# Mixing the last expert pair in three column parts, and the next layer's first norm by half tiles

## The diff under test

- The last pair of each layer does its down projection in three column parts (512, 256, 256), each split and mixed by itself; the last part is written to `M0` instead of the second bank of `slotp[1]`. The counting of `y_half` and `y_lo_ready` follows, and the second-last pair waits for the `ys_lo` of the pair ahead of it before it writes `M0`.
- The adds to `xs` behind it are done by halves of a tile, in the order tile by tile before the next layer, and half by half before the stores.
- Layer 1's first norm takes its squares by half tiles, each half as soon as it is added. The square root's table is loaded inside the last pair.
- Between the layers, the low part of the first piece of weights is formed by GpSimd; the high and low parts of pieces 2 and 3 come later in the order of ScalarE and VectorE; the second half of tile 1's transposes moves between the first projection's matmuls.
- The output is stored in four half tiles instead of two tiles.

The diff, without signal declarations and lines that only rename a wait:

```diff
@@ -281,6 +281,7 @@
         posf = small[:, 42:44]
+        ss_left = small[:, 94:96]
...
@@ -353,10 +357,21 @@
+        def wait_low(eng, l, i):
+            ready, n = (first_lo, 1) if i == 0 else (lo_ready, i)
+            eng.wait_ge(ready.sem, ready.at(l, n))
...
             return 16 * (l * MIX_USES[slot] + k - (slot == 0))
+        def y_parts(odd, late):
+            if late and odd:
+                return ((0, 512, slotp[1][:, 0:512]), (512, 768, slotp[1][:, 512:768]), (768, D, M0[:, 0:256]))
+            return ((0, 512, slotp[1][:, 0:512]), (512, D, slotp[1][:, 512:D]))
...
@@ -505,11 +522,17 @@
-            for t in range(NT):
-                sp.wait_ge(x_add[t], start + BASE)
-                settle(sp)
-                sp.dma_start(out.rearrange("b (t p) d -> p (b t) d", p=P)[:, t, :], xs[:, t, :]).then_inc(x_out, 16)
-            sp.wait_ge(x_out, 16 * NT)
+            out_tiles = out.rearrange("b (t p) d -> p (b t) d", p=P)
+            for half in range(2):
+                for t in range(NT):
+                    if half == 0:
+                        sp.wait_ge(x_half[t], DEPTH)
+                    else:
+                        sp.wait_ge(x_add[t], start + BASE)
+                    settle(sp)
+                    cols = slice(half * 512, (half + 1) * 512)
+                    sp.dma_start(out_tiles[:, t, cols], xs[:, t, cols]).then_inc(x_out, 16)
+            sp.wait_ge(x_out, 16 * 2 * NT)
...
@@ -558,11 +582,13 @@
                                 if t == 1:
+                                    if l:
+                                        norm1_transposes(1, (1,))
...
                             for n in range(2 * half, 2 * half + 2):
-                                pe.wait_ge(lo_ready.sem, lo_ready.at(l, n + 1))
+                                wait_low(pe, l, n)
...
@@ -648,13 +674,13 @@
                 else:
-                    keep_busy(3)
+                    keep_busy(6)
...
                 keep_busy(1)
-                norm1_transposes(1)
+                norm1_transposes(1, (0,) if l else (0, 1))
...
@@ -934,7 +960,7 @@
                     if t == 0:
-                        pe.wait_ge(y_lo_ready, 2 * n)
+                        pe.wait_ge(y_lo_ready, 3 * n + Y_BASE)
...
@@ -944,6 +970,21 @@
+                def last_mix(n, quads):
+                    pe.wait_ge(selT_sb, quads)
+                    pe.wait_ge(x_add[1], n)
+                    for i, (a, b) in enumerate(((0, 512), (512, 768), (768, 1024))):
+                        pe.wait_ge(y_lo_ready, 3 * n - 2 + i + Y_BASE)
+                        for t in range(NT):
+                            for k, part in enumerate((ys_hi, ys_lo)):
+                                last = mm((G1, M1)[t][:, a:b], selT[:, 1, t * P:(t + 1) * P], part[:, a:b],
+                                          start=k == 0, stop=k == 1, skip_group_check=True)
+                            if i == 0:
+                                last.then_inc(mix_early.sem, 1)
+                            elif i == 2:
+                                last.then_inc(mix_ps, 1)
...
@@ -963,6 +1004,8 @@
                             wv = weights(6 * odd + idx, None if late else 6 * n + idx, it0, late)
+                            if late and not odd and idx == 0:
+                                pe.wait_ge(y_lo_ready, 3 * it + Y_BASE)
...
@@ -995,20 +1038,24 @@
                     pe.wait_ge(x_add[0], it + BASE)
+                    def down(part, wv, o, a, b):
+                        for f in range(2 * part, 2 * part + 2):
+                            for i in range(2):
+                                at = f % 2 * D
+                                last = mm(o[i * CAP:(i + 1) * CAP, :], hTs[:, f * P + i * CAP:f * P + (i + 1) * CAP],
+                                          wv[:, i, at + a:at + b], start=f == 0, stop=f == FC - 1,
+                                          skip_group_check=True)
+                        return last
                     for part in range(2):
                         wv = weights(6 * odd + 4 + part, None if late else 6 * n + 4 + part, it0, late)
-                        for half in range(2):
-                            for f in range(2 * part, 2 * part + 2):
-                                for i in range(2):
-                                    at = f % 2 * D + half * 512
-                                    last = mm(G1[i * CAP:(i + 1) * CAP, half * 512:(half + 1) * 512],
-                                              hTs[:, f * P + i * CAP:f * P + (i + 1) * CAP],
-                                              wv[:, i, at:at + 512], start=f == 0, stop=f == FC - 1,
-                                              skip_group_check=True)
-                            if half == 1:
+                        for a, b, o in y_parts(odd, late):
+                            last = down(part, wv, o, a, b)
+                            if b == D:
                                 last.then_inc(half_used, 1)
                             elif part == 1:
-                                last.then_inc(y_half, 1)
+                                last.then_inc(y_half, 1 if late and odd else 2)
...
@@ -1026,8 +1073,7 @@
                     pair(it + 1, 1)
-                for t in range(NT):
-                    mix(end, 1, end // 2, t)
+                last_mix(end, end // 2)
...
@@ -1074,20 +1120,35 @@
                     A(blk(5 + t), xs[:, t, :], ACT.Square, accum_out=ss[:, t:t + 1]).then_inc(rms_sq.sem, 1)
-                    act.wait_ge(rms_sq.sem, rms_sq.at(l, NT * n + t + 1))
+                    act.wait_ge(rms_sq.sem, rms_sq.at(l, NT * (n + l) + t + 1))
...
-                if l:
+                def norm_stats_by_half(t):
+                    act.wait_ge(x_half[t], l)
+                    A(blk(14 + t, width=512), xs[:, t, 0:512], ACT.Square, accum_out=ss_left[:, t:t + 1])\
+                        .then_inc(rms_sq.sem, 1)
+                    act.wait_ge(rms_sq.sem, rms_sq.at(l, 2 * t + 1))
+                    A(ss_left[:, t:t + 1], ss_left[:, t:t + 1], ACT.Identity, bias=eps, scale=1.0 / D)\
+                        .then_inc(rms_part, 1)
+                    act.wait_ge(x_add[t], start + BASE)
+                    A(blk(14 + t, off=512, width=512), xs[:, t, 512:D], ACT.Square, accum_out=ss[:, t:t + 1])\
+                        .then_inc(rms_sq.sem, 1)
+                    act.wait_ge(rms_sq.sem, rms_sq.at(l, 2 * t + 2))
+                    act.wait_ge(rms_part, t + 1)
+                    A(sd[:, t:t + 1], ss[:, t:t + 1], ACT.Sqrt, bias=ss_left[:, t:t + 1], scale=1.0 / D)\
+                        .then_inc(rms_sd.sem, 1)
+                if l == 0:
+                    warm_sqrt()
+                else:
                     split_ahead(J_VA, 1 - PIECES)
-                warm_sqrt()
-                if l:
-                    split_ahead(J_VA, 2 - PIECES)
...
                         act.wait_ge(x_in[t], 16)
+                        norm_stats(0, t)
                     else:
-                        act.wait_ge(x_add[t], start + BASE)
-                    norm_stats(0, t)
+                        norm_stats_by_half(t)
...
@@ -1095,7 +1156,7 @@
                             .then_inc(hT_hi_ready.sem, 1)
-                    split_ahead(J_VA, 1 - PIECES + t)
+                    split_ahead(J_VA, 1 + l - PIECES + t)
...
@@ -1307,27 +1368,37 @@
-                def pair(it, odd):
+                def pair(it, odd, late=False):
                     act.wait_ge(half_used, gate_done(it))
...
                     A(hTs, slotp[0][:, 0:FC * P], ACT.Copy).then_inc(hT_sb, 1)
+                    if late and odd:
+                        warm_sqrt()
                     act.wait_ge(selT_sb, it // 2 + 1)
-                    for half in range(2):
-                        s = slice(half * 512, (half + 1) * 512)
-                        if half:
+                    parts = y_parts(odd, late)
+                    for i, (a, b, o) in enumerate(parts):
+                        if b == D:
                             act.wait_ge(half_used, pair_done(it))
                         else:
-                            act.wait_ge(y_half, it + 1)
-                        A(ys_hi[:, s], slotp[1][:, s], ACT.Copy, scale=gslot[:, odd:odd + 1])\
-                            .then_inc(y_hi_ready, 1)
+                            act.wait_ge(y_half, 2 * it + i + 4 - len(parts))
+                        A(ys_hi[:, a:b], o, ACT.Copy, scale=gslot[:, odd:odd + 1])\
+                            .then_inc(y_hi_ready, 2 if i and len(parts) == 2 else 1)
...
                 with act.Fori(start + PAIRS - 2, end, 2) as it:
-                    pair(it, 0)
-                    pair(it + 1, 1)
+                    pair(it, 0, late=True)
+                    pair(it + 1, 1, late=True)
                 start = end
...
+        @block.gpsimd
+        def _(pool):
+            for l in range(1, DEPTH):
+                pool.wait_ge(hi_ready.sem, hi_ready.at(l, 1))
```

(67 more changed lines are left out.)

## What the kernel has to compute

```python
D_MODEL, SEQ, DEPTH, N_EXPERTS, EXPERT_FF = 1024, 256, 2, 16, 512
def rmsnorm(x, gain):
    y = x * lax.rsqrt(jnp.mean(x * x, axis=-1, keepdims=True) + RMS_EPS)
    return y * gain
def expert_rows(xb, e):
    return (jax.nn.silu(xb @ w_gate[e]) * (xb @ w_up[e])) @ w_down[e]
for l in range(DEPTH):
    h = rmsnorm(x, norm1_gain[l])
    x = x + mixer_block(h, ...)          # begins with h @ w_in
    h = rmsnorm(x, norm2_gain[l])
    x = x + moe_ffn(h, router_w, router_b, w_gate[l], w_up[l], w_down[l])
return x
```

## The kernel as it stood

| | before |
|---|---|
| time, median of 3 | 1118.53 us (1118.07 to 1119.0) |
| the profiled execution's own time | 1118.4 us |
| its span in the trace | 1116.6 us |
| TensorE busy | 1092.6 us (98%) |
| VectorE busy | 572.4 us (51%) |
| ScalarE busy | 465.6 us (42%) |
| GpSimd busy | 0.2 us |
| mean granted clock of TensorE | 0.999 of full speed |

### One profiled run, no edit

How to read it: one execution, slowest core, us unless ns; L and a number is a source line. 1 busy time by engine, 2 the same in 40 slices (tenths; PEclk the granted TensorE clock), 3 DMA queues, 4 the chain that set the end, 5 groups by cost and what they waited for, 6 DMA issues and landing times.

```text
span 1116.6 us, 14331 instructions
## 1 busy us (share of the span) xinstructions
PE 1092.6 (98%) x5822; PEld 755.3 (68%) x5822; DVE 572.4 (51%) x906; ACT 465.6 (42%) x746; POOL 0.2 (0%) x4
## 2 busy tenths in 40 slices
PE   8999999999999999999999999999999999999997
PEld 6998888888886344434379988888888753444432
DVE  6669574656565123323277686745575642323222
ACT  5677565566543001010166856755655420010000
POOL 0000000000000000000000000000000000000000
PEclk9999999999999999999999999999999999999999
DMA  9545454263777999999964344452449699999995
GB/s 373 225 151 187 148 191 154 76 226 151 285 294 311 430 427 428 427 427 428 420 258 181 128 183 151 151 191 92 171 154 368 247 370 430 427 427 428 427 427 247
DMA packets 23955, 313.14 MB, mean 280 GB/s; under 512 B 3153, under 2 KB 3281, under 8 KB 5457
## 3 DMA queue, kind: packets, MB, share of 16 engines
q1 hardware_dynamic: 23616, 312.22, 69.8%
q10 hardware_dynamic: 272, 0.00, 0.0%
HBM read 311.16 MB, written 1.05 MB: 280 GB/s over the span
## 4 chain that ended last, share of the span: by engine, by line
PE 87%; DMA 6%; DVE 4%; ACT 2%; issue 1%; DVEq 0%; SPq 0%
PE slot L639 35%; PE M L971 16%; PE slot L1004 9%; PE slot L622 8%; DMA arena<-in_w_up 6%; PE slot L865 3%; PE slot L930 2%; PE slot L568 2%; PE M L823 1%; PE slot L943 1%; PE M L801 1%; PE M L943 1%; PE M L772 1%; PE M L812 1%; PE M L746 1%
## 5 line engine op out<-in xcount | busy, mean ns | idle before, releaser
L1402 DVE TENSOR_TENSOR w_lo<-ring,w_hi 128x1024 fp32r<-128x1024 f32 x199 | 239.4, 1223 | 153.6 <-ACT w_hi L1061 152.1
L1061 ACT ACTIVATE w_hi<-ring 128x1024 fp32r<-128x1024 f32 x200 | 208.2, 1055 | 102.2 <-PE slot L639 70.6
L639 PE MATMUL slot<-w_hi,hT_hi 128*128 128x512 f32 x480 | 192.5, 401 | 0.0
L639 PE MATMUL slot<-w_lo,hT_hi 128*128 128x512 f32 x480 | 187.3, 390 | 0.0
L639 PE MATMUL slot<-w_hi,hT_lo 128*128 128x512 f32 x480 | 187.0, 390 | 0.0
L1835 DVE TENSOR_TENSOR arena<-arena,M 128x512 f32<-128x512 f32 x16 | 11.0, 688 | 203.4 <-PE M L971 203.4
L639 PEld LDWEIGHTS slot<-w_lo,hT_hi 128*128 128x128 f32 x480 | 90.1, 188 | 19.4
L639 PEld LDWEIGHTS slot<-w_hi,hT_hi 128*128 128x128 f32 x480 | 90.2, 188 | 18.8 <-issue 0.8
L639 PEld LDWEIGHTS slot<-w_hi,hT_lo 128*128 128x128 f32 x480 | 90.3, 188 | 18.1 <-issue 0.5
L622 PE MATMUL slot<-hT_hi,w_hi 128*128 128x256 f32 x256 | 73.4, 287 | 0.0
L622 PE MATMUL slot<-hT_hi,w_lo 128*128 128x256 f32 x256 | 72.4, 283 | 0.0
(11 more groups left out here) (278 smaller groups left out, 1650.2 us busy)
## 6 DMA issues: line engine op xcount, KB each, us to landing
ring<-in_w_mix SPq DMA_DIRECT2D x48, 2048.0 KB, 8.2
ring<-in_w_down SPq DMA_DIRECT2D x18, 2048.0 KB, 19.7
arena<-in_w_gate SPq DMA_DIRECT2D x12, 2048.0 KB, 18.8
ring_down<-in_w_gate SPq DMA_DIRECT2D x12, 2048.0 KB, 20.3
ring<-in_w_up SPq DMA_DIRECT2D x10, 2048.0 KB, 19.8
ring_up<-in_w_up SPq DMA_DIRECT2D x6, 2048.0 KB, 16.8
ring_odd<-in_w_up SPq DMA_DIRECT2D x6, 2048.0 KB, 21.0
arena<-in_w_up SPq DMA_DIRECT2D x6, 2048.0 KB, 22.4
```

What stands on the lines that cost most here:

```text
L639: last = mm(o[:, t * 512:(t + 1) * 512], h[:, 2 * n + cc, t * P:(t + 1) * P], w[:, cc * 512:(cc + 1) * 512], start=n == cc == k == 0, stop ...
L1061: A(piece_of(w_hi, i), source(i), ACT.Copy).then_inc(hi_ready.sem, 1)
L1402: v.tensor_tensor(piece_of(w_lo, i), source(i), piece_of(w_hi, i), ALU.subtract)\
```

## Measured

The kernel needs nearly the same time, 0.3% less.

| | before | after |
|---|---|---|
| time, median | 1118.36 us (1117.9 to 1119.0, 9 runs) | 1114.91 us (1114.48 to 1116.07, 9 runs) |
| ratio, 95% interval | | 0.997 [0.9962, 0.9979] |
| the profiled execution's own time | 1118.4 us | 1114.48 us |
| its span | 1116.6 us | 1112.6 us |
| GpSimd busy | 0.2 us | 2.6 us |

The change is 3.4 us faster, 0.3% of the time, and the interval lies clear of 1. To say where, each trace is cut at four places: the end of layer 0's last down projection, the end of the 48 first matmuls of layer 1 (where the low-rank matmuls, `PE M ... x32`, follow), the end of layer 1's last down projection, and the end of the last add to `xs`.

The account below looks back on a forecast made before the run. TensorE was taken to bound both changed stretches, waiting there. Gains of 1.9 us at the end of layer 1 and 0.7 us between the layers, together 2.6 to 2.8 us, gave 1115.8 us, range 1114.2 to 1117.4.

Parts of the forecast that it names:

- both of its terms: The gains summed to 2.6 to 2.8 us: 1.9 us at the end of layer 1, 0.7 us between the layers.
- The end of the kernel: End of layer 1: adds end 1.5 us earlier, stores take 0.4 us less; sum 1.9 us.
- four half adds of 0.69 us: End of layer 1: VectorE, free at 1108.6, does four half adds, ending near 1111.4 instead of 1112.9.
- The stores: End of layer 1: the last quarter store moves 256 KB instead of 512 KB, 0.4 us off 3.0 us.
- Between the layers: Layer 1's 48 first matmuls could start near 563.6 but, with waits, end only 0.7 us before 577.4.
- what is given back: Layer 1's first matmuls: transposes among them (0.65 us) and waits of 0.4, 0.2 and 0.8 us for late weight pieces.
- the norm, forecast 1.5 us sooner: Between the layers: shorter tail and squares by halves bring the first norm forward by about 1.5 us.
- 6 us of room: Between the layers: GpSimd has some 6 us for its subtraction.
- The way to the other side: Between the layers: GpSimd's subtraction over 8 us or slowing VectorE, first matmuls end 4 us later: 1120.8 us; slower had 0.07.
- Nothing given back later: Rest of layer 1: no gain is lost later, because the expert loads follow the mixer's progress.
- The extra wait of the second-last pair: Second-last pair: its extra wait hides behind the gather.

## Afterwards

### Why the prediction was right in direction, and where its steps missed

The time before was 1118.36 us and after 1114.91 us, where 1115.8 us was predicted, in a range of 1114.2 to 1117.4. The measured gain is 3.4 us, where 2.6 to 2.8 us was summed; both of its terms were too small.

**Main cause.** What had to run after TensorE's last down matmul of each layer became shorter: 2.26 us at the end of the kernel (last add ends 3.43 us instead of 5.34 us after that matmul, and the stores finish 0.35 us sooner behind it), and 1.54 us between the layers. At the end of the kernel the finer column parts and the half tiles do it alone. Between the layers (from layer 0's last down matmul to the end of layer 1's 48 first matmuls) they do nothing by themselves: with both of them in, but the old order of the weight pieces and transposes and the first low part on VectorE, the stretch took 21.67 us, as before (21.69 us). Nor does the new order by itself, with the low part on GpSimd: the stretch took 22.28 us and the kernel was 0.13% slower. The piece that joins them is the low part's move to GpSimd. Added to the finer parts and half tiles alone, it brings the stretch to 20.62 us, 1.07 of the 1.54 us; the new order of pieces and transposes adds the other 0.47 us (20.15 us). With all else changed and only this subtraction put back on VectorE, the stretch took 21.87 us: it costs 1.72 us, more than the whole gain. Before, VectorE did it for nothing while it waited for the mix. Once the mix comes sooner it stands ahead of the adds on which the norm hangs, and VectorE waits another 0.47 us for ScalarE's high part before it.

**The end of the kernel: 1.9 us predicted, 2.26 us measured.** The step said that four half adds of 0.69 us would run from 1.0 us after the last down matmul to 3.8 us. They did run back to back from 0.96 us on, but 0.60 us apart: an add of 0.68 us overlaps the next one's start, so four took 2.47 us and not 2.76 us. The stores gave 0.35 us, 0.4 us predicted. With the last pair's columns back in two halves, the adds ended 4.04 us after the last down matmul, with the adds and stores back to whole tiles 4.24 us. Half tiles alone thus give 1.3 us and three column parts alone 1.1 us of the 1.91 us; the two gains overlap.

**Between the layers: 0.7 us predicted, 1.54 us measured. The term that was mis-sized is what is given back.** The first matmuls start 2.91 us sooner after the last down matmul (7.50 us instead of 10.41 us). The sum had 2.8 us (from 566.37 to 563.6), nearly right, and so was the norm, forecast 1.5 us sooner: tile 0's square root came 2.05 us sooner after that matmul, tile 1's, on which the last transposes ahead of the first matmuls hang, 1.54 us. But what is given back is 1.37 us, where the sum had 2.05 us: 0.65 us of transposes and waits of 0.4, 0.2 and 0.8 us. The trace has no wait for weight piece 1 (the second of four), one of 0.4 us ahead of piece 2 and one of 0.3 us ahead of piece 3; the transposes took 0.45 us. Of the other 0.3 us, 0.2 us is a slower start behind the two waits, where the second matmul follows the first after 0.30 and 0.33 us and not after 0.23 us; 0.1 us is not told apart. That the pieces come late and are waited for was right. The late pieces and transposes are worth little: with only them put back to the old order, the stretch took 0.47 us more, and under the long tail of before they are a loss (22.28 us with GpSimd's subtraction, against 21.69 us).

**GpSimd: seen only as a risk.** The prediction gave its subtraction 6 us of room and asked whether it might be too slow; it did not price what VectorE would have cost there, though its gain of 1.5 us for the first norm rested on it: with the subtraction back on VectorE, tile 1's square root came 6.94 us after the last down matmul, where it took 6.79 us before and 5.25 us after the change. GpSimd took 2.38 us and was done 4.1 us before the first matmul that needed its result (559.42 against 563.53). The Trainium skill, "GPSIMD Engine Reference", section "Engine selection", holds GpSimd to be about twice as slow as VectorE for elementwise work with two inputs; the trace agrees, 2.38 us against 1.22 us for the same 128x1024 subtraction. Here the slower engine was the right one, since it was idle and off the chain.

**The way to the other side did not occur.** It was that GpSimd's subtraction takes over 8 us or slows VectorE, and was priced at 1120.8 us; by its own terms (4 us lost, 1.9 us won, from 1118.5 us) it is 1120.6 us. VectorE's add beside the subtraction took 0.69 us, the next two together 1.28 us, as those at the end of the kernel (0.68 us each, 0.60 us apart), where GpSimd does nothing. The Trainium skill, "SBUF — State Buffer", section "Who interferes with whom", states that a VectorE instruction with at most one input in SBUF, outside the modes that use two ports, does not contend with GpSimd; these adds read `xs` from SBUF and the other operand from PSUM, and the trace agrees, 0.69 us beside GpSimd against 0.68 us without it.

**Nothing given back later: right.** The rest of layer 1 took 530.20 us against 530.16 us. The reason given, that the expert loads follow the mixer's progress, is borne out: the first expert load of layer 1 was issued 1.80 us sooner (834.94 against 836.74). It matters, since from 892 to 1102 us the DMA engines are 98% to 99% busy in both kernels. The extra wait of the second-last pair does not show in it, and neither does the square root's table load of 1.28 us, which lies inside the last pair while TensorE works.

**What stays open.** The stretches sum to 3.8 us of gain and the medians differ by 3.45 us; the profiled execution of the kernel after was its fastest. The rest of the profiled spans' difference, 0.24 us, arose ahead of the first stretch and is of the size by which traces of these kernels differ there. Two parts of the change were never put back: the square root's table load, which before lay in the same wait as the subtraction (1.28 us on ScalarE from 557.42, with the split of piece 1 behind it), and the six instead of three small matmuls that keep TensorE busy; what they are worth is not shown. The third column part in the bank of the second was not tried, because TensorE would write that bank while ScalarE reads it; what the other bank itself is worth is thus not measured. With the new order alone the median was 1.4 us over that of before, the profiled execution 0.7 us. In that trace the boundary took 0.59 us more, the rest of layer 1 0.53 us more and the adds 0.13 us more, while the time ahead of them was 0.5 us less. The times of its executions go with the clock: the five with a mean granted clock of 0.999 or more took 1118.64 to 1119.79 us, the six with 0.995 to 0.998 took 1119.62 to 1120.77 us. With only the subtraction put back on VectorE it is the same (1116.32 to 1116.63 us at 0.999 and more, 1117.10 to 1118.35 us at 0.998), and so its median lies 2.5 us over the kernel after and its profiled execution 1.84 us. What lowers the granted clock in some executions is not shown.

### What to carry to other kernels

When a wait on the chain is shortened, look at what else ran inside it: an instruction that was free there (here 1.22 us on VectorE) becomes the next thing on the chain, and can cost the whole gain. Move it to an idle engine, even one half as fast, or behind the work that the chain needs (the second was not tried here). And try the parts of such a change together: between the layers, neither the shorter tail nor the new order gained anything by itself here, while the shorter tail with the one instruction moved gained 1.07 of the 1.54 us.

### What the runs showed of the hardware

- Consecutive 128x512 adds on VectorE, each 0.68 us in the trace, start 0.60 us apart. Sums of back-to-back instructions from their durations are thus some 0.08 us an instruction too high.
- A 256-column instruction of the kind of `ys_hi` took 0.47 us on ScalarE against 0.69 us for 512 columns, and `ys_lo` 0.48 us against 0.75 us on VectorE: a cut in half saves about a third.
- A square of a 128x1024 tile on ScalarE took 1.06 us and of a half tile 0.61 us, each with its own 0.19 us to read the accumulator. From the start of the first square to the end of the last read, tile 1 took 1.65 us in two halves and 1.14 us as a whole: 0.3 us more for the second start and read, and 0.2 us for the small instruction between them that adds the constant. The half tiles as a whole still paid: with adds, squares and stores put back to whole tiles, the stretch between the layers took 0.90 us more.
- Beside GpSimd's subtraction of 128x1024 elements (2.38 us), a 128x512 add on VectorE with one operand in PSUM took 0.69 us, against 0.68 us without it.
